# Weight remainders of an fp32 decoder trunk: GpSimd's subtractions replaced by a negation on ScalarE and an accumulating DMA

## The chip, the cores and the metric

The kernel runs on one NeuronCore of one Trainium2 chip. The metric is the device time of one execution in microseconds (us), lower is better. The engines are named as in the profile: PE is TensorE (PEld its weight load), ACT is ScalarE, DVE is VectorE, POOL is GpSimd, SP is SyncE.

## The reference

The model is a two-layer decoder trunk on x of 512 tokens by 1024 features, all in float32. Its six sub-layers are, in order: FFN, attention, FFN, FFN, a gated linear recurrence (HGRN2), FFN.

```python
def swiglu(x, w1, w3, w2):                       # w1, w3: 1024 x 2816, w2: 2816 x 1024
    return (jax.nn.silu(x @ w1) * (x @ w3)) @ w2

for l in range(DEPTH):                           # DEPTH = 2
    h = swiglu(x, ffn_w1[l, 0], ffn_w3[l, 0], ffn_w2[l, 0])
    x = layer_norm(DEEPNORM_ALPHA * x + 0.5 * h, ln_g[l, 0], ln_b[l, 0])
    h = hybrid_attention(...) if l % 2 == 0 else hgrn2(...)   # x @ w_in, a mixer, @ w_out
    x = layer_norm(DEEPNORM_ALPHA * x + h, ln_g[l, 1], ln_b[l, 1])
    h = swiglu(x, ffn_w1[l, 1], ffn_w3[l, 1], ffn_w2[l, 1])
    x = layer_norm(DEEPNORM_ALPHA * x + 0.5 * h, ln_g[l, 2], ln_b[l, 2])
```

## The kernel before

**Split products.** Every float32 operand of a large product is held as two parts in the type fp32r: a rounded part "hi", and the remainder "lo", which is the operand less its rounded part. One product becomes three matmuls (`three`, L1506 to L1508): hi by hi, hi by lo, lo by hi.

**Slabs.** The weights come in 133 slabs of 1 MB (128 partitions by 2048 floats), numbered through the program: 25 in each FFN, 13 in attention, 20 in HGRN2. The text numbers them within their phase. A slab passes through a ring of three slots, and three tensors belong to a slot: `raw` (as loaded), `w_hi` and `w_lo`. Its way is

1. SP loads it into `raw` (`load_slab`, L531), once the slot's `raw` is free;
2. ACT rounds it, `w_hi <- raw` (`high`, L757), once it has landed and PE has left the slot's last weights (`w_free`); it counts `hi_ready`;
3. POOL forms `w_lo <- raw - w_hi` in four pieces of 128x512 (`low`, L694) and counts `lo_ready`. For the first two slabs of the program DVE does this;
4. PE waits for `lo_ready` and multiplies.

After step 3 the slot's `raw` is free for the next load. Each engine runs its instructions strictly in program order, and the order is written out by hand.

**FFN.** Slabs 0 to 20 alternate between w1 and w3 (gate and up projection, `up`). They use two of the three slots by turns, because the third holds halves of two w2 slabs for Strassen's scheme: per round p of four, seven products `P1` to `P7` of half-size blocks stand between four `up` calls (order `up` 4p+4, P1, P2, `up` 4p+5, P6, P5, `up` 4p+6, P7, P3, `up` 4p+7, P4). Their sums and remainders are made on DVE and ACT (L790, L1060), not on POOL. Slab 21 (w2, `down`), 22 (w3, `up`), 23 and 24 (w2, `last_downs`) end the phase one after another. In the last two, PE turns the first normalised token tiles for the next phase (`turn`, L1530), ACT rounds them (`turn_high`, L762), DVE forms their remainder (`turn_low`, L1015) and then adds further pieces of the output (`add_piece`, L1116), for which PE waits by `y_added` before it starts the next phase. Slabs 0, 1 and 2 of the next phase are rounded in the midst of this.

**Attention and HGRN2.** Projection work is cut in quarters, which fill the time of PE between the small products of the mixer. In attention, ACT copies turned probabilities out of PSUM (`probs_first_bank`, L887) for the product with the values (L1789).

Of the kernel before, what the change touches and what calls it, by code (L numbers as in the profile page):

```python
# [25 lines left out]
F32 = mybir.dt.float32  # L26
F32R = mybir.dt.float32r
ALU = mybir.AluOpType
ACT = mybir.ActivationFunctionType
# [10 lines left out]
SLAB = 2048  # L40
RING = 3
# [165 lines left out]
def build_trunk(nc, x_in, w1, w3, w2, ln_g, ln_b, aw_in, sinks, aw_out, hw_in, hnorm, hw_out, lbs_in, out,  # L207
# [23 lines left out]
    with ExitStack() as ctx:  # L231
# [3 lines left out]
        def sem(name):  # L235
            return ctx.enter_context(nc.semaphore(name))
# [122 lines left out]
        hi_ready = sem("hi_ready")  # L359
        lo_ready = sem("lo_ready")  # L360
        up1_done = sem("up1_done")
        up3_done = sem("up3_done")
# [86 lines left out]

        raw_free, w_free, raw_loads = {}, {}, {}  # L450
        last_raw, last_w, n_loads = {}, {}, [0] * RING
        for n, ph in enumerate(phases):
# [3 lines left out]
            for i, name in enumerate(names):  # L456
# [6 lines left out]
                raw_loads[s] = 16 * n_loads[slot]  # L463
                last_raw[slot] = lo_ready, s + 1
                if name is None and (i < UPS or i == UPS + 1):
# [59 lines left out]
        def _(sp):  # L525
# [7 lines left out]
            def load_even(n, f, p, src):  # L533

                if p:
                    sp.wait_ge(right_lo_ready, right_count(f, p - 1, "T2"))
                else:
                    sp.wait_ge(lo_ready, bases[n][0] + 3)
                sp.dma_start(raw[:, spare_slot[n], :].rearrange("p (c n) -> p c n", n=D), src).then_inc(even_landed, 16)
# [106 lines left out]
        def _(pool):  # L646
# [42 lines left out]
            def low(s):  # L689

                pool.wait_ge(hi_ready, s + 1)
                for part in range(4):
                    cols = slice(part * SLAB // 4, (part + 1) * SLAB // 4)
                    op = pool.tensor_tensor(w_lo[:, slot_of[s], cols], raw[:, slot_of[s], cols],  # L694
                                            w_hi[:, slot_of[s], cols].bitcast(F32), ALU.subtract)
                op.then_inc(lo_ready, 1)

# [54 lines left out]
        def _(act):  # L752
            def high(s):
                act.wait_ge(raw_landed[slot_of[s]], raw_loads[s])
                if w_free[s]:
                    act.wait_ge(*w_free[s])
                act.activation(w_hi[:, slot_of[s], :], raw[:, slot_of[s], :], ACT.Copy).then_inc(hi_ready, 1)  # L757

            def turn_high(turn, t):
# [743 lines left out]
        def _(pe):  # L1503
# [30 lines left out]
            def up(s, G, done, freed, b0):  # L1534

                pe.wait_ge(lo_ready, s + 1)
                for j in range(2):
                    pe.wait_ge(freed, 2 * G - 1 + j)
                    features(bank[b0 + j], slot_of[s], j, slice(0, T)).then_inc(done, 1)
# [24 lines left out]
            def begin(n, first_two):  # L1564
# [15 lines left out]
                else:  # L1580
                    if phases[n - 1][0] != "ffn":
                        turn(n, 0)
                        turn(n, 1)
                    pe.wait_ge(lo_ready, bases[n][0] + 1)
                    pe.wait_ge(y_added, FREE_AT_START + 8 * K - 2)
# [3 lines left out]
                first_two(0, 0, (0, 1))  # L1589
                pe.wait_ge(lo_ready, bases[n][0] + 2)  # L1590
                if n:
# [27 lines left out]
            def down_quarter(s, K, H, t, banks, last=False, odd=False):  # L1619

                slot = slot_of[s]
                if t == 0:
                    pe.wait_ge(lo_ready, s + 1)
                    pe.wait_ge(h_lo_done, 2 * H + 2)
# [11 lines left out]
            def end_mixer(s, K, H):  # L1636
# [11 lines left out]

                pe.wait_ge(lo_ready, s + 2)
                pe.wait_ge(h_lo_done, 2 * H + 2)  # L1650
# [6 lines left out]
            def last_downs(n, s, K, H):  # L1657
# [14 lines left out]

                pe.wait_ge(lo_ready, s + 1)
                pe.wait_ge(h_lo_done, 2 * H)
                pe.wait_ge(y_added, FREE_AT_START + 8 * K)
                part(0, (0, 1))
                pe.wait_ge(lo_ready, s + 2)
                pe.wait_ge(h_lo_done, 2 * H + 2)
# [44 lines left out]
            def projected(s, name, quarter, block):  # L1723
# [3 lines left out]
                if quarter == 0:  # L1727
                    pe.wait_ge(lo_ready, s + 1)
                if half == 0:
# [224 lines left out]
```

## Time and profile before

| | |
|---|---|
| median of 3 runs | 1950.18 us (1949.72 to 1950.34) |
| span of the profiled execution | 1948.8 us |
| what lies around it, median less span | 1.4 us |
| PE busy | 1928.0 us, 99% of the span |
| DVE, POOL, ACT busy | 1084.5, 898.8, 633.4 us |
| DMA: moved, engines' time | 185.45 MB, 28.5% for the loads' queue |
| granted TensorE clock, mean | 0.998 |

The span runs from the first to the last instruction of one execution taken by the hardware profiler. Its execution has no separate time of its own here; the median of the runs stands for it, and the difference of 1.4 us is taken as what lies around the span. "Busy" counts an engine's instructions, not its waits.

### The profile page before, as it was taken

Reading aid. Unit: us, or ns where it says so; the run is one execution under the profiler, and the core shown is the slowest. Engines: PE = TensorE matmul, PEld = TensorE weight load, DVE = VectorE, ACT = ScalarE, POOL = GpSimd, SP = SyncE. Lnnn points to the kernel's source line nnn. Section 1 sums busy time; section 2 is a strip of 40 time slices with the busy share of each in tenths; the row PEclk is TensorE's granted clock in tenths of the full one; section 3 lists DMA queues with packets and bytes.
Section 4 is the critical chain, followed back from the end, with each engine's and each line's share of the span. In section 5 each row is a group of like instructions: output and inputs, shape, how many; then the busy total and the mean of one; then the engine's idle time right before and its main releaser. Section 6 shows DMA issues by size and latency. Waiting matters only on the chain.

```text
span 1948.8 us, 26135 instructions
## 1 busy us (share of the span) xinstructions
PE 1928.0 (99%) x10793; PEld 1633.9 (84%) x10793; DVE 1084.5 (56%) x1620; ACT 633.4 (32%) x789; POOL 898.8 (46%) x596
## 2 busy tenths in 40 slices
PE   8999999999999999999999999999999999999997
PEld 8888888978788888888988888889988988888886
DVE  2755473555373665653465647265544675546655
ACT  3333232264423233322333323232233123323321
POOL 4453555533324455445445446444433345355544
PEclk9999999999999999999999999999999999999999
DMA  6232322321204333232423232322222222332321
GB/s 235 92 106 87 130 87 87 106 74 66 66 23 152 109 107 108 65 108 87 152 87 108 65 129 87 108 87 88 69 84 66 66 77 97 108 128 89 108 66 44
DMA packets 135590, 185.45 MB, mean 95 GB/s; under 512 B 3360, under 2 KB 119088, under 8 KB 135472
## 3 DMA queue, kind: packets, MB, share of 16 engines
q1 hardware_dynamic: 135312, 183.53, 28.5%
q8 instruction: 85, 1.39, 0.3%
q10 hardware_dynamic: 160, 0.26, 0.1%
q14 instruction: 33, 0.27, 0.0%
HBM read 181.42 MB, written 2.10 MB: 94 GB/s over the span
## 4 chain that ended last, share of the span: by engine, by line
PE 97%; DVE 2%; DMA 1%; ACT 0%; issue 0%; SPq 0%; POOL 0%; DVEq 0%; ACTq 0%
PE psum L1506 31%; PE psum L1507 30%; PE psum L1508 30%; PE psum L1816 2%; PE psum L1757 1%; PE psum L1530 1%; PE psum L1789 1%; PE psum L1770 1%; DMA raw<-in_ffn_w 1%; PE psum L1844 0%; PE psum L1847 0%; PE psum L1834 0%; DVE xt_lo L1015 0%; DVE arena L1212 0%; ACT w_hi L757 0%
## 5 line engine op out<-in xcount | busy, mean ns | idle before, releaser
L694 POOL TENSOR_TENSOR w_lo<-raw,w_hi 128x512 fp32r<-128x512 f32 x524 | 848.8, 1652 | 922.4 <-ACT w_hi L757 897.8
L1506 PE MATMUL psum<-xt_hi,w_hi 128*128 128x512 f32 (+1 forms) x1824 | 675.0, 370 | 2.2 <-DVE w_lo L1372 0.9
L1507 PE MATMUL psum<-xt_lo,w_hi 128*128 128x512 f32 (+1 forms) x1824 | 670.8, 368 | 0.0
L1508 PE MATMUL psum<-xt_hi,w_lo 128*128 128x512 f32 (+1 forms) x1824 | 670.7, 368 | 0.0
L1506 PEld LDWEIGHTS psum<-xt_hi,w_hi 128*128 128x128 f32 x1824 | 343.8, 188 | 65.3 <-issue 4.5
L1508 PEld LDWEIGHTS psum<-xt_hi,w_lo 128*128 128x128 f32 x1824 | 343.8, 189 | 57.1
L1507 PEld LDWEIGHTS psum<-xt_lo,w_hi 128*128 128x128 f32 x1824 | 343.9, 189 | 55.9
L757 ACT ACTIVATE w_hi<-raw 128x2048 fp32r<-128x2048 f32 x132 | 251.7, 1911 | 345.4 <-PE psum L1508 343.5
L1076 DVE SCALAR_TENSOR_TENSOR x<-psum,x 128x512 f32<-128x512 f32 x224 | 145.6, 684 | 131.5 <-PE psum L1508 128.3
L771 ACT ACTIVATE gate<-psum 128x512 f32<-128x512 f32 x88 | 52.5, 598 | 307.9 <-PE psum L1508 307.9
L1506 PE MATMUL psum<-w_hi,xt_hi 128*128 128x256 f32 (+2 forms) x448 | 139.8, 312 | 0.0
L1116 DVE SCALAR_TENSOR_TENSOR x<-psum,x 128x512 f32<-128x512 f32 x124 | 83.0, 687 | 100.8 <-PE psum L1508 100.5
L1508 PE MATMUL psum<-w_hi,xt_lo 128*128 128x256 f32 (+2 forms) x448 | 136.6, 305 | 0.0
L1507 PE MATMUL psum<-w_lo,xt_hi 128*128 128x256 f32 (+2 forms) x448 | 136.6, 305 | 0.0
L1506 PE MATMUL psum<-w_hi,a_hi 128*128 128x512 f32 x336 | 132.1, 393 | 0.9 <-DVE x L1116 0.9
L1506 PE MATMUL psum<-w_hi,h_hi 128*128 128x512 f32 x336 | 132.8, 395 | 0.0
L1507 PE MATMUL psum<-w_lo,a_hi 128*128 128x512 f32 x336 | 132.3, 394 | 0.0
L1507 PE MATMUL psum<-w_lo,h_hi 128*128 128x512 f32 x336 | 132.2, 394 | 0.0
L1508 PE MATMUL psum<-w_hi,h_lo 128*128 128x512 f32 x336 | 130.7, 389 | 0.0
L1508 PE MATMUL psum<-w_hi,a_lo 128*128 128x512 f32 x336 | 130.5, 388 | 0.0
L1060 DVE TENSOR_TENSOR w_lo<-raw_odd,w_hi 128x1024 fp32r<-128x1024 f32 x48 | 59.1, 1231 | 109.6 <-ACT w_hi L790 109.6
L1023 DVE TENSOR_TENSOR hid<-psum,gate 128x512 f32<-128x512 f32 x48 | 33.2, 691 | 148.9 <-PE psum L1508 148.0
(178 smaller groups left out, 2147.1 us busy)
## 6 DMA issues: line engine op xcount, KB each, us to landing
raw<-in_ffn_w SPq DMA_DIRECT2D x115, 1024.0 KB, 5.4
raw_odd<-in_ffn_w SPq DMA_DIRECT2D x16, 1024.0 KB, 5.1
raw<-in_hgrn_w_in SPq DMA_DIRECT2D x16, 1024.0 KB, 5.5
raw<-in_attn_w_in SPq DMA_DIRECT2D x9, 1024.0 KB, 6.2
raw<-in_attn_w_out SPq DMA_DIRECT2D x4, 1024.0 KB, 4.9
raw<-in_hgrn_w_out SPq DMA_DIRECT2D x4, 1024.0 KB, 5.0
lng<-in_ln_g SPq DMA_DIRECT2D x6, 512.0 KB, 4.3
lnb<-in_ln_b SPq DMA_DIRECT2D x6, 512.0 KB, 5.4
```

The source lines that it names most:

```text
L694: op = pool.tensor_tensor(w_lo[:, slot_of[s], cols], raw[:, slot_of[s], cols], w_hi[:, slot_of[s], cols].bitcast(F32), ALU.subtract)
L757: act.activation(w_hi[:, slot_of[s], :], raw[:, slot_of[s], :], ACT.Copy).then_inc(hi_ready, 1)
L771: act.activation(gate[:, j, :], bank[j][:], ACT.Silu).then_inc(gate_done, 1)
L1023: dve.tensor_tensor(dst[:, j, :], bank[2 + j][:], gate[:, j, :], ALU.mult).then_inc(hid_done, 1)
L1060: dve.tensor_tensor(lo, right_source(n, name), hi.bitcast(F32), ALU.subtract).then_inc(right_lo_ready, 1)
L1076: dve.scalar_tensor_tensor(out=x_piece(row, t, half), in0=bank[b0 + t][:], scalar=weight / ALPHA, in1=x_piece(row, t, half), op0=ALU.mult, ...
L1116: dve.scalar_tensor_tensor(out=part, in0=banks[k % len(banks)][:], scalar=weight / ALPHA, in1=part, op0=ALU.mult, op1=ALU.add).then_inc(y_ ...
L1506: pe.matmul(out_, w[0], xs[0], start=first, stop=False)
L1507: pe.matmul(out_, w[0], xs[1], start=False, stop=False)
L1508: return pe.matmul(out_, w[1], xs[0], start=False, stop=last)
L1530: mm = pe.transpose(bank[4 + 2 * (t % 2) + b][:, c * P:(c + 1) * P], x[:, t, (4 * b + c) * P:(4 * b + c + 1) * P], ident[:])
L1816: mm = pe.matmul(out_, ks[:, g % 2, h, keys], rhs, start=True, stop=True)
```

## The change

From slab 2 on, ACT writes two tensors from `raw`: `w_hi` as before, and right behind it `w_lo`, the same copy with a scale of -1. POOL subtracts no more. It waits for the negated part and issues one DMA of 1 MB from `raw` to `w_lo`, both in SBUF, that adds what it reads to what stands there. The landing of this DMA (a semaphore for each slot, `lo_landed`) takes the place of `lo_ready` in every wait: PE's, and SP's before it loads the slot's `raw` again. Slabs 0 and 1 stay as they were.

```diff
             def low(s):
 
-                pool.wait_ge(hi_ready, s + 1)
-                for part in range(4):
-                    cols = slice(part * SLAB // 4, (part + 1) * SLAB // 4)
-                    op = pool.tensor_tensor(w_lo[:, slot_of[s], cols], raw[:, slot_of[s], cols],
-                                            w_hi[:, slot_of[s], cols].bitcast(F32), ALU.subtract)
-                op.then_inc(lo_ready, 1)
+                pool.wait_ge(negated, s - 1)
+                pool.dma_start(w_lo[:, slot_of[s], :], raw[:, slot_of[s], :],
+                               accum_op=ALU.add).then_inc(lo_landed[slot_of[s]], 16)
...
                 act.activation(w_hi[:, slot_of[s], :], raw[:, slot_of[s], :], ACT.Copy).then_inc(hi_ready, 1)
+                if s >= 2:
+                    act.activation(w_lo[:, slot_of[s], :], raw[:, slot_of[s], :], ACT.Copy,
+                                   scale=-1.0).then_inc(negated, 1)
...
-                last_raw[slot] = lo_ready, s + 1
+                if s < 2:
+                    lo_done[s] = lo_ready, s + 1
+                else:
+                    n_added[slot] += 1
+                    lo_done[s] = lo_landed[slot], 16 * n_added[slot]
+                last_raw[slot] = lo_done[s]
...
-                pe.wait_ge(lo_ready, s + 1)
+                pe.wait_ge(*lo_done[s])
```

The last pair of lines stands for all of PE's waits for a slab.

**The end of an FFN on ACT.** Slabs 21 to 24 are rounded here (L757, in the changed kernel L761), between the gates (L771, now L778) and the rounding of the hidden values (L797, now L804). Before:

```order
L757 ACTIVATE w_hi<-raw 128x2048 [waits product_done,raw_landed2]
L771 ACTIVATE gate<-psum 128x512 [waits hid_done,up1_done] x2
L757 ACTIVATE w_hi<-raw 128x2048 [waits up3_done,raw_landed0]
L757 ACTIVATE w_hi<-raw 128x2048 [waits up1_done,raw_landed1]
L797 ACTIVATE h_hi<-hid_odd 128x512 [waits y_done,hid_done] x2
L757 ACTIVATE w_hi<-raw 128x2048 [waits y_done,raw_landed2]
```

and now:

```order
L761 ACTIVATE w_hi<-raw 128x2048 [waits product_done,raw_landed2]
L763 ACTIVATE w_lo<-raw 128x2048
L778 ACTIVATE gate<-psum 128x512 [waits hid_done,up1_done] x2
L761 ACTIVATE w_hi<-raw 128x2048 [waits up3_done,raw_landed0]
L763 ACTIVATE w_lo<-raw 128x2048
L761 ACTIVATE w_hi<-raw 128x2048 [waits up1_done,raw_landed1]
L763 ACTIVATE w_lo<-raw 128x2048
L804 ACTIVATE h_hi<-hid_odd 128x512 [waits y_done,hid_done] x2
L761 ACTIVATE w_hi<-raw 128x2048 [waits y_done,raw_landed2]
L763 ACTIVATE w_lo<-raw 128x2048
```

Behind each rounding pass now stands the pass that writes `w_lo`; slab 23's rounding comes behind slab 22's negation.

**The passage from an FFN to the next phase on ACT.** Slab 0 and slab 1 of the next phase, then the first two token tiles (L762, now L769), then slab 2. Before:

```order
L757 ACTIVATE w_hi<-raw 128x2048 [waits up3_done,raw_landed0]
L757 ACTIVATE w_hi<-raw 128x2048 [waits first_down_of_two,raw_landed1]
L762 ACTIVATE xt_hi<-psum 128x4x128 [waits turn_done] x4
L757 ACTIVATE w_hi<-raw 128x2048 [waits y_done,raw_landed2]
L762 ACTIVATE xt_hi<-psum 128x4x128 [waits turn_done] x4
```

and now:

```order
L761 ACTIVATE w_hi<-raw 128x2048 [waits up3_done,raw_landed0]
L763 ACTIVATE w_lo<-raw 128x2048
L761 ACTIVATE w_hi<-raw 128x2048 [waits first_down_of_two,raw_landed1]
L763 ACTIVATE w_lo<-raw 128x2048
L769 ACTIVATE xt_hi<-psum 128x4x128 [waits turn_done] x4
L761 ACTIVATE w_hi<-raw 128x2048 [waits y_done,raw_landed2]
L763 ACTIVATE w_lo<-raw 128x2048
L769 ACTIVATE xt_hi<-psum 128x4x128 [waits turn_done] x4
```

The rounding of the turned token tiles now stands behind two passes of slab 1, not one.

**The steady part of an FFN on POOL.** Here POOL holds nothing but the remainders. Before, three slabs in the steady state:

```order
L694 TENSOR_TENSOR w_lo<-raw,w_hi 128x512 [waits hi_ready]
L694 TENSOR_TENSOR w_lo<-raw,w_hi 128x512 x3
L694 TENSOR_TENSOR w_lo<-raw,w_hi 128x512 [waits hi_ready]
L694 TENSOR_TENSOR w_lo<-raw,w_hi 128x512 x3
L694 TENSOR_TENSOR w_lo<-raw,w_hi 128x512 [waits hi_ready]
L694 TENSOR_TENSOR w_lo<-raw,w_hi 128x512 x3
```

and now POOL's rows from slab 2 of the first FFN to slab 2 of attention:

```order
L699 DMA w_lo<-raw 128x2048 [waits negated,lo_ready,masks_step]
L699 DMA w_lo<-raw 128x2048 [waits negated] x23
L705 TENSOR_TENSOR rstd<-vareps,neghalf 128x1 [waits var_ready] x2
L699 DMA w_lo<-raw 128x2048 [waits negated]
L705 TENSOR_TENSOR rstd<-vareps,neghalf 128x1 [waits var_ready] x2
L699 DMA w_lo<-raw 128x2048 [waits negated,ln_done]
```

Each four subtractions have become one DMA; the two powers for the layer norm (`rstd`) keep their places among them.

## Rows read from the trace of the kernel before

**Rows 1.** The page, part 1: busy time, share of the span, instructions of each engine.

```profile
PE 1928.0 (99%) x10793; PEld 1633.9 (84%) x10793; DVE 1084.5 (56%) x1620; ACT 633.4 (32%) x789; POOL 898.8 (46%) x596
```

**Rows 2.** Waits of PE: line, releaser, total us, times, longest.

```profile
PE psum L1574 <- DMA x<-in_x: 4.6, 2, 3.9
...
PE psum L1825 <- DVE arena L1212: 0.3, 1, 0.3
```

**Rows 3.** The page, part 5: groups, busy us, mean ns, idle before, releaser.

```profile
L694 POOL TENSOR_TENSOR w_lo<-raw,w_hi 128x512 fp32r<-128x512 f32 x524 | 848.8, 1652 | 922.4 <-ACT w_hi L757 897.8
...
L757 ACT ACTIVATE w_hi<-raw 128x2048 fp32r<-128x2048 f32 x132 | 251.7, 1911 | 345.4 <-PE psum L1508 343.5
```

**Rows 4.** The page, parts 3 and 6: DMA queues; issues, KB each, us to landing.

```profile
q1 hardware_dynamic: 135312, 183.53, 28.5%
...
q10 hardware_dynamic: 160, 0.26, 0.1%
...
raw<-in_attn_w_out SPq DMA_DIRECT2D x4, 1024.0 KB, 4.9
```

**Rows 5.** DMA answer, issues by line: the one copy from SBUF to SBUF.

```profile
gate<-gate ACTq DMA_DIRECT2D x2, 128.0 KB, 6.7
```

**Rows 6.** Timeline, end of the first FFN, ACT: start us, us, instruction, idle before.

```profile
310.77 1.92 ACT L757 ACTIVATE w_hi<-raw 128x2048 fp32r<-128x2048 f32 x1 [15.37 <-PE psum L1508]
...
322.08 3.71 ACT L757 ACTIVATE w_hi<-raw 128x2048 fp32r<-128x2048 f32 x2
```

**Rows 7.** Timeline, the same place, PE weight loads (PEld).

```profile
321.17 0.19 PEld L1506 LDWEIGHTS psum<-w_hi,h_hi 128*128 128x128 f32 x1
332.15 0.19 PEld L1506 LDWEIGHTS psum<-xt_hi,w_hi 128*128 128x128 f32 x1
```

**Rows 8.** Timeline, slab 9 of the first FFN, ACT.

```profile
123.44 1.90 ACT L757 ACTIVATE w_hi<-raw 128x2048 fp32r<-128x2048 f32 x1
```

**Rows 9.** Timeline, slab 9, PE weight loads.

```profile
132.93 0.19 PEld L1506 LDWEIGHTS psum<-w_hi,h_hi 128*128 128x128 f32 x1
138.42 0.19 PEld L1506 LDWEIGHTS psum<-xt_hi,w_hi 128*128 128x128 f32 x1
```

**Rows 10.** Timeline, right remainder made between, DVE.

```profile
125.34 1.22 DVE L1060 TENSOR_TENSOR w_lo<-raw,w_hi 128x1024 fp32r<-128x1024 f32 x1
```

**Rows 11.** Timeline, slab 3 of the first FFN, ACT.

```profile
37.08 3.72 ACT L757 ACTIVATE w_hi<-raw 128x2048 fp32r<-128x2048 f32 x2
```

**Rows 12.** Timeline, slab 3, PE weight loads.

```profile
48.42 0.19 PEld L1506 LDWEIGHTS psum<-xt_hi,w_hi 128*128 128x128 f32 x1
```

**Rows 13.** Timeline, first FFN to attention, ACT.

```profile
359.95 1.92 ACT L757 ACTIVATE w_hi<-raw 128x2048 fp32r<-128x2048 f32 x1 [12.73 <-PE psum L1508]
361.77 1.07 ACT L762 ACTIVATE xt_hi<-psum 128x512 fp32r<-128x512 f32 x2
363.94 1.09 ACT L762 ACTIVATE xt_hi<-psum 128x512 fp32r<-128x512 f32 x2 [1.10 <-PE psum L1530]
```

**Rows 14.** Timeline, first FFN to attention, DVE.

```profile
364.57 1.29 DVE L1015 TENSOR_TENSOR xt_lo<-psum,xt_hi 128x512 fp32r<-128x512 f32 x2 [0.89 <-ACT xt_hi L762]
365.77 1.28 DVE L1116 SCALAR_TENSOR_TENSOR x<-psum,x 128x512 f32<-128x512 f32 x2
```

**Rows 15.** Timeline, first FFN to attention, PE weight loads.

```profile
367.12 0.19 PEld L1506 LDWEIGHTS psum<-xt_hi,w_hi 128*128 128x128 f32 x1 [0.47 <-POOL w_lo L694]
```

**Rows 16.** Timeline, second FFN to third, ACT.

```profile
926.73 1.92 ACT L757 ACTIVATE w_hi<-raw 128x2048 fp32r<-128x2048 f32 x1 [12.73 <-PE psum L1508]
```

**Rows 17.** Timeline, second FFN to third, PE weight loads.

```profile
939.65 0.19 PEld L1506 LDWEIGHTS psum<-xt_hi,w_hi 128*128 128x128 f32 x1
```

**Rows 18.** Timeline, attention, ACT.

```profile
416.02 1.90 ACT L757 ACTIVATE w_hi<-raw 128x2048 fp32r<-128x2048 f32 x1
417.90 0.60 ACT L887 ACTIVATE arena<-psum 128x512 f32<-128x512 f32 x1
```

**Rows 19.** Timeline, attention, PE weight loads.

```profile
418.65 1.51 PEld L1789 LDWEIGHTS psum<-arena 128*64 128x64 f32 x28 [0.33 <-issue]
```

More of the change, by code:

```diff
@@ L360, in build_trunk @@
         lo_ready = sem("lo_ready")
+        negated = sem("negated")
+        lo_landed = [sem(f"lo_landed{i}") for i in range(RING)]
         up1_done = sem("up1_done")
@@ L448, in right_sum_count @@
             return 4 * (NP * f + p) + RIGHT_SUMS.index(name) + 1
-        raw_free, w_free, raw_loads = {}, {}, {}
-        last_raw, last_w, n_loads = {}, {}, [0] * RING
+        raw_free, w_free, raw_loads, lo_done = {}, {}, {}, {}
+        last_raw, last_w, n_loads, n_added = {}, {}, [0] * RING, [0] * RING
         for n, ph in enumerate(phases):
@@ L537, in load_even @@
                 else:
-                    sp.wait_ge(lo_ready, bases[n][0] + 3)
+                    sp.wait_ge(*lo_done[bases[n][0] + 2])
                 sp.dma_start(raw[:, spare_slot[n], :].rearrange("p (c n) -> p c n", n=D), src).then_inc(even_landed, 16)
@@ L1583, in begin @@
                         turn(n, 1)
-                    pe.wait_ge(lo_ready, bases[n][0] + 1)
+                    pe.wait_ge(*lo_done[bases[n][0]])
                     pe.wait_ge(y_added, FREE_AT_START + 8 * K - 2)
@@ L1589, in begin @@
                 first_two(0, 0, (0, 1))
-                pe.wait_ge(lo_ready, bases[n][0] + 2)
+                pe.wait_ge(*lo_done[bases[n][0] + 1])
                 if n:
@@ L1622, in down_quarter @@
                 if t == 0:
-                    pe.wait_ge(lo_ready, s + 1)
+                    pe.wait_ge(*lo_done[s])
                     pe.wait_ge(h_lo_done, 2 * H + 2)
@@ L1647, in quarter @@
                         mm.then_inc(y_done, 1)
-                pe.wait_ge(lo_ready, s + 2)
+                pe.wait_ge(*lo_done[s + 1])
                 pe.wait_ge(h_lo_done, 2 * H + 2)
@@ L1671, in part @@
                     return mm
-                pe.wait_ge(lo_ready, s + 1)
+                pe.wait_ge(*lo_done[s])
                 pe.wait_ge(h_lo_done, 2 * H)
@@ L1676, in last_downs @@
                 part(0, (0, 1))
-                pe.wait_ge(lo_ready, s + 2)
+                pe.wait_ge(*lo_done[s + 1])
                 pe.wait_ge(h_lo_done, 2 * H + 2)
@@ L1727, in projected @@
                 if quarter == 0:
-                    pe.wait_ge(lo_ready, s + 1)
+                    pe.wait_ge(*lo_done[s])
                 if half == 0:
```

## The prediction

> **What bounds the kernel now.** I read busy times first, then who waits, then single slabs. PE is busy for 1928.0 of 1948.8 us [rows 1], so the span is PE's work, and only what PE waits for can give time back. The waits of PE come in ten rows from 4.6 down to 0.3 us, 10.3 us in all, and none of them names POOL; the longest is for x at the start [rows 2]. POOL's 848.8 us of subtractions [rows 3] are therefore all hidden, and a change that frees POOL can win next to nothing. What can be lost is each slab's margin: the time from the end of its rounding pass (L757) to the moment PE wants it.
>
> **The margins.** PE's need is the first weight load behind the wait.
>
> - Slab 21 of an FFN: rounded at 310.77 + 1.92 = 312.69, wanted at 321.17: 8.48 us [rows 6, 7].
> - Slab 22: two passes merged start at 322.08, the first ends at 323.99, wanted at 332.15: 8.16 us [rows 6, 7].
> - Slabs 9, 13 and 17: 125.34 to 138.42: 13.08 us [rows 8, 9].
> - Slab 3 of the first FFN, behind a late start: 39.00 to 48.42: 9.42 us [rows 11, 12].
> - Slab 1 of an FFN behind an FFN: 928.65 to 939.65: 11.00 us [rows 16, 17].
>
> I took the same difference for every slab. Of the others none is under 12 us, except slab 2 of the first FFN (11.9); most in an FFN have 16 to 19 us and those of the mixers 20 to 40.
>
> **What is removed.** 524 subtractions, 848.8 us of POOL [rows 3], all under PE. Worth 0: PE's work is the cover, before and after.
>
> **What is added on ACT.** 131 passes of 128x2048. The rounding pass of the same size takes 1.911 us [rows 3], so I take 1.91: 250 us on an engine that is busy for 633.4 us [rows 1]. The passes cost something only where ACT's next instruction is urgent. In the steady part of an FFN it is not. The right block that DVE finishes at 126.56 is wanted by PE at 132.93, 6.4 us later [rows 9, 10], and I found no smaller margin there for what ACT or DVE make: 0. Two places have less.
>
> *From an FFN to the next phase.* Slab 1's pass starts at 359.95, and the turned token tiles are rounded from 361.77 on [rows 13]. They now start 1.91 later, at 363.68; the four passes of 0.53 need the second tile turned only for the third, which starts at 364.7 rather than 363.94. DVE makes four remainders at a pitch of 0.60, first from 364.3, so it ends them near 366.7, where it went on to the next additions at 365.77 [rows 14]. These end 0.9 later than their 367.05, and PE, which started at 367.12 [rows 15], waits for them: 0.9 us. Three such passages (behind FFNs 1, 2 and 3 of 4): **2.7 us**. Behind the mixers the token tiles come over 1 us after the negation: 0.
>
> *In attention.* A rounding pass from 416.02 stands right before the copy of probabilities at 417.90, which ends at 418.50 [rows 18]. PE loads 28 weights in 1.51 us from 418.65; the first 12 belong to the unit before, so the copy is wanted at 419.3 [rows 19]. Its margin of 0.75 against a delay of 1.91 leaves 1.15. The same pattern comes again with a gap of 0.1 (1.05), and once with a margin of 1.6 (0.3): **2.5 us**. In HGRN2 the copies have 2.0 us or more of margin where the whole 1.91 meets them: 0.
>
> **What is added on DMA.** The trace has no accumulating DMA, so its time D from issue to landing is bounded from both sides.
>
> - Below: a plain load of 1 MB with the longest rows lands in 4.9 us [rows 4]. The new DMA reads source and destination, so it can't be shorter.
> - Above: the one SBUF-to-SBUF copy takes 6.7 us for 128 KB [rows 5]. Its queue took 0.1% of 16 engines for 0.26 MB [rows 4], 31 us of engine time, or 7.8 us on each of 16 engines for 1 MB (0.1% is rounded, so this is rough). Read twice, with some 5.7 us of fixed time, that gives 21 us.
> - Chosen: the loads' queue took 28.5% of 16 x 1948.8 us for 183.53 MB [rows 4], which is 3.2 us per MB slab and leaves about 2.0 us fixed of the usual 5.2. Two reads give 2 x 3.2 + 2.0 = 8.4. Loads hold near 30% of the engines' time, and slab 24's load falls on slab 22's DMA, so I take **D = 9**. It is nearer the loads than the small copy, because the copy's queue waited long before its few packets moved.
>
> The budget of D is the margin less the 1.91 of the negation.
>
> - Slabs 21 and 22: 6.6 and 6.25. The round of slab 22 is gated by the gates, before PE reaches slab 21, so a stall at slab 21 (2.4) also widens slab 22's budget: together 9 - 6.25 = 2.75, and four FFNs give **11.0 us**.
> - Slab 3 of the first FFN: budget 7.5, **1.5 us**.
> - Slab 1 of an FFN behind an FFN, and of HGRN2: 9.1, and 10.0 once PE is 0.9 late at the passage: 0.
> - Slabs 9, 13, 17: 11.2: 0. All others have 10 or more: 0.
> - Behind slab 22's DMA stands slab 23's, issued two passes later; it is wanted only 10.9 us after slab 22: 0.
> - `raw` comes free later, by D + 1.91 less the four subtractions of 1652 ns on average [rows 3]: 4.3 us. Two slabs lie between, and the loads that I followed (22 to 26) still land before ACT wants them: 0.
> - POOL's `rstd` powers lose their queue behind the subtractions: a gain that PE doesn't see, 0.
>
> **Sum.** 11.0 + 1.5 + 2.7 + 2.5 = 17.7. Against the profiled 1948.8 this is a span of 1966.5; with the 1.4 us that lie between span and median, **1968 us**.
>
> **A rule against the change.** By the rows a plain 1 MB transfer has 3.2 us of data time [rows 4], which I doubled. The Trainium skill (Collectives: The Full Stack, The bandwidth ceiling) says the same of the adding DMA: it is slower for its two source reads on one ring, not for the addition. With the figure of its page DMA: Bandwidth & Descriptors (Anatomy of one DMA), 2.0 us plus the bytes at 436 GB/s, an estimate of D would be 2.0 + 2 x 2.4 = 6.8; the sum would then be 4 x 0.55 + 5.2, or 1958 us. No row here shows which of the two holds.
>
> **The rivals.**
>
> *The accumulation is short and ACT's passes are all that is left.* With D from 4.9 to 7.0, slabs 21 and 22 cost 0 to 3 us and slab 3 nothing: 1950.2 + 5.2 + 0 to 3 = 1955 to 1958. For it speaks 4.9 us of a plain load [rows 4]; against it, the second read. The 6.8 us worked out from the pages of the Trainium skill falls here, with 1958. 0.15.
>
> *The accumulation is slow.* Every us beyond 9 costs 4 us at slabs 21 and 22, and from 11.2 on another 12 at slabs 9, 13 and 17. At D = 12: 23.0 + 4.5 + 9.6, about 4 at slab 24, 6 at the first slabs of phases, 5.2 on ACT: 2003. At D = 21 two slots no longer cover a slab. Of four slabs in a round (budgets 17.6, 14.4, 11.2, 17.1) a stall shortens the next, and the sum settles at 13 us, times 16 rounds: 210, with 60 at slabs 21 and 22 near 2230. For it speaks the 6.7 us of the small copy [rows 5]. 0.25.
>
> *Nothing is lost.* If D stays under 6.25 and the 0.9 and 1.15 us of ACT's delay are made up by DVE and PE (a margin that is 1 us wider than I read at each of the six places decides it), the time is 1950: within 0.2%. 0.08.
>
> *It is faster.* If DVE is slowed by POOL's subtractions beside it, DVE's chain at the passages gets shorter without them, and PE's waits for it shrink. PE's waits other than for x at the start come to 10.3 - 4.6 = 5.7 us [rows 2], so at best 1945, and only with D under 6.25 and no delay from ACT. 0.02.
>
> *The forecast*, D from 7 to 11: 0.50, with 1958 at one end; at D = 11 the sum is 19 + 3.5 + 2 + 5.2, 1980.
>
> **How the numbers follow.** A change below 0.2% (3.9 us) can't be told from none here. Slower takes the forecast, the slow accumulation and nearly all of the first rival: 0.50 + 0.25 + 0.13 = 0.88; same takes 0.08 + 0.02 = 0.10; faster 0.02. The range for 8 in 10 goes from 1955, at ACT's delays alone, to 2020, D of about 13, leaving a tenth on each side. The forecast's own range is 1958 to 1980.
>
> **What would show it.** Right: DMA of 1 MB from `raw` to `w_lo` landing in 8 to 10 us; waits of PE for it of about 2 us at slab 21 of each FFN, none at slab 9; a PE wait of about 1 us for `add_piece` at three passages and two of about 1 us for the copy in attention; PE's busy time unchanged, a granted clock near 1. Wrong: D beyond 11, then waits in every round of an FFN; a stall long enough that the clock falls; waits of ACT for late loads; or an issue of the DMA that holds POOL for microseconds.

## The result and the profile after

The changed kernel takes 1971.51 us (median of 4 runs, 1969.73 to 1973.32), the kernel before beside it 1949.95 us (4 runs). The ratio is 1.0112, with a 95% interval of 1.0099 to 1.0124: 22 us slower. The profiled execution has a time of 1970.05 us and a span of 1968.3 us, against 1948.8 before; the 19.5 us between the two spans are what is looked for below. Two of the four executions (1972.98 and 1973.32 us) are some 3 us longer than the profiled one, at a mean granted clock of 0.996 instead of 0.997; they have no profile, so what they lose beyond it was not seen.

The page after, parts 1, 3, 5 and 6: busy times; the DMA queues; the two passes on ACT and POOL's issues with busy us, mean ns and idle time before; DMA issues with us from issue to landing. They answer to [rows 1, 3, 4].

```profile
PE 1933.5 (98%) x10793; PEld 1635.3 (83%) x10793; DVE 983.7 (50%) x1620; ACT 858.5 (44%) x920; POOL 162.4 (8%) x203
...
q0 software_dynamic: 18864, 137.37, 35.4%
q1 hardware_dynamic: 135312, 183.53, 27.8%
...
L761 ACT ACTIVATE w_hi<-raw 128x2048 fp32r<-128x2048 f32 x132 | 252.2, 1911 | 357.5 <-PE psum L1515 335.8
...
L763 ACT ACTIVATE w_lo<-raw 128x2048 fp32r<-128x2048 f32 x131 | 249.0, 1901 | 0.0
L699 POOL DMA_DIRECT2D w_lo<-raw x131 | 112.0, 855 | 1637.6 <-ACT w_lo L763 1586.7
...
w_lo<-raw POOLq DMA_DIRECT2D x131, 1024.0 KB, 7.7
```

POOL lost 736 us of busy time and ACT gained 225. Neither shows in the time, since PE sets it. The new DMA lands in 7.7 us (median), not 9. It raises the bytes moved from 185 to 323 MB: a second queue with 35.4% of the engines' time stands beside the loads' 27.8%.

Who waits now, on PE and once on ACT (total us, times, longest), to be held against [rows 2]:

```profile
PE psum L1823 <- ACT arena L862: 5.8, 1, 5.8
PE psum L1513 <- DMA w_lo<-raw: 5.4, 3, 2.0
PE psum L1581 <- DMA x<-in_x: 4.1, 1, 4.1
PE psum L1513 <- DVE x L1123: 3.3, 4, 0.9
PE psum L1796 <- issue: 1.4, 2, 0.8
...
ACT w_hi L761 <- DMA raw<-in_ffn_w: 16.0, 5, 5.2
```

The second and the fifth row are new; the fifth is attention, where PE comes to the turned probabilities. The first was 0.7 us before, the fourth 0.9 in one wait, and the last 1.9 in one. The longest wait of PE does not name the new DMA at all, but ACT, in HGRN2.

To place the loss I laid PE's weight loads of the two traces side by side, instruction by instruction (the order on PE is the same), and noted where the changed kernel falls further behind:

| Place | Falls behind by, us | Sum | Predicted |
|---|---|---|---|
| slabs 21 and 22 of the four FFNs | 0.60+0.45, 0.61+0.44, 0.56+0.50, 0.59+0.42 | 4.2 | 11.0 |
| passages behind FFNs 1, 2, 3 | 0.81, 0.80, 0.81 | 2.4 | 2.7 |
| attention | 0.36, 1.01, 0.89, 0.27, 0.61 | 3.1 | 2.5 |
| slab 3 of the first FFN | 0 | 0 | 1.5 |
| slab 3 of FFNs 2, 3 and 4 | 2.38, 2.39, 1.79 | 6.6 | 0 |
| HGRN2, first product behind slab 3's passes (L1823) | 5.10 | 5.1 | 0 |
| right behind it, PE at half clock | 1.4 | 1.4 | 0 |

That makes 22.8. The start takes back 0.6, two waits in HGRN2 that shrink take back 1.25, and the rest goes in tenths: 19.5.

**The passage** from the first FFN to attention, timeline after, ACT, DVE and PEld (start us, us, instruction; in brackets idle before), against [rows 13 to 15]:

```profile
362.06 1.90 ACT L763 ACTIVATE w_lo<-raw 128x2048 fp32r<-128x2048 f32 x1
363.86 2.04 ACT L769 ACTIVATE xt_hi<-psum 128x512 fp32r<-128x512 f32 x4
...
366.87 1.28 DVE L1123 SCALAR_TENSOR_TENSOR x<-psum,x 128x512 f32<-128x512 f32 x2
...
368.22 0.19 PEld L1513 LDWEIGHTS psum<-xt_hi,w_hi 128*128 128x128 f32 x1 [1.28 <-issue]
```

The four token passes now run together from 363.86 instead of in two pairs, DVE's additions start at 366.87 instead of 365.77, and PE stands 1.28 us before 368.22, where it stood 0.47. The row of before puts those 0.47 us down to POOL [rows 15]. They were not POOL's: in a run further down in which POOL subtracts nothing and the passes are moved, they are there again.

```profile
366.68 0.19 PEld L1526 LDWEIGHTS psum<-xt_hi,w_hi 128*128 128x128 f32 x1 [0.47 <-issue]
```

**The burst at the start of a phase.** When the last tile of a layer norm is done, SP issues the two loads of the next norm's parameters (512 KB each) and then two slabs. In the changed kernel POOL issues slab 2's accumulation in the same microsecond. DMA issues of such a moment at the start of the second FFN, with median us to landing; first before (window from 589.0 to 591.6), then after (592.5 to 594.5):

```profile
raw<-in_ffn_w SPq DMA_DIRECT2D x2, 1024.0 KB, 9.9
lng<-in_ln_g SPq DMA_DIRECT2D x1, 512.0 KB, 5.2
lnb<-in_ln_b SPq DMA_DIRECT2D x1, 512.0 KB, 6.1
```

```profile
raw<-in_ffn_w SPq DMA_DIRECT2D x2, 1024.0 KB, 15.5
w_lo<-raw POOLq DMA_DIRECT2D x1, 1024.0 KB, 11.7
lng<-in_ln_g SPq DMA_DIRECT2D x1, 512.0 KB, 5.1
lnb<-in_ln_b SPq DMA_DIRECT2D x1, 512.0 KB, 6.2
```

The parameters land as before. The two slab loads take 15.5 us instead of 9.9 (slab 3's own 13.7 instead of 8.7, slab 4's 17.3 instead of 11.2), and the accumulation 11.7. What follows, timeline after, SPq, ACT, POOL and PEld:

```profile
593.65 1.79 SPq L538 DMA_DIRECT2D raw<-in_ffn_w  x2
...
607.37 1.92 ACT L761 ACTIVATE w_hi<-raw 128x2048 fp32r<-128x2048 f32 x1 [4.11 <-DMA raw<-in_ffn_w]
609.19 1.90 ACT L763 ACTIVATE w_lo<-raw 128x2048 fp32r<-128x2048 f32 x1
...
611.39 0.86 POOL L699 DMA_DIRECT2D w_lo<-raw  x1 [17.46 <-ACT w_lo L763]
...
621.28 0.19 PEld L1513 LDWEIGHTS psum<-xt_hi,w_hi 128*128 128x128 f32 x1 [2.41 <-DMA w_lo<-raw]
```

ACT waits 4.11 us for slab 3. Its accumulation, issued at 611.39, lands 9.9 us later, and PE waits 2.41 us. While it is under way, the loads of the left and right halves for Strassen's products land, at 613.9 and 618.2, and slab 4's accumulation is issued at 615.4.

In HGRN2 the same late load does something else. Timeline after, SPq, ACT and PEld, and then two stretches of the windows (us, busy time of each engine, granted clock, DMA share, GB/s):

```profile
1310.03 1.06 SPq L538 DMA_DIRECT2D raw<-in_hgrn_w_in  x2
...
1324.40 1.91 ACT L761 ACTIVATE w_hi<-raw 128x2048 fp32r<-128x2048 f32 x1 [4.26 <-DMA raw<-in_hgrn_w_in]
1326.22 1.89 ACT L763 ACTIVATE w_lo<-raw 128x2048 fp32r<-128x2048 f32 x1
1328.13 1.28 ACT L862 ACT_TABLE_LOAD   x1
1329.42 1.09 ACT L862 ACTIVATE arena<-psum 128x512 f32<-128x512 f32 x2
...
1330.56 1.79 PEld L1823 LDWEIGHTS psum<-arena 128*64 128x64 f32 x32 [5.99 <-ACT arena L862]
```

```profile
1327.20:1334.00 6.80, 3.44 (x39) 3.32 (x40) 1.39 (x3) 6.77 (x6) 0.86 (x1) 0.50 0.89 207
1334.00:1341.00 7.00, 7.00 (x82) 6.83 (x82) 4.59 (x6) 0.67 (x2) 0.84 (x1) 1.00 0.98 173
```

PE does not want slab 3 here. It wants two copies of the mixer's values (`arena`, L862), and on ACT these stand behind slab 3's two passes. Slab 3's load landed 14.4 us after its issue (8.4 before), so ACT sat at L761 with the urgent copies queued behind it. PE waited 5.99 us, until 1330.56. Within this wait, at 1327.2, the granted clock fell to 0.50, and it stayed there until 1334.

### The profile page after: what moved, and what is told of

The parts are those of the page before. It is cut to its first block, busy times and chain, and to the rows that moved or that the text cites. A ratio compares the mean times of both kernels' runs of the same rounds, so it can differ in the third digit from the quotient of the medians.

```text
span 1968.3 us, 25873 instructions
## 1 busy us (share of the span) xinstructions
PE 1933.5 (98%) x10793; PEld 1635.3 (83%) x10793; DVE 983.7 (50%) x1620; ACT 858.5 (44%) x920; POOL 162.4 (8%) x203
## 3 DMA queue, kind: packets, MB, share of 16 engines
q0 software_dynamic: 18864, 137.37, 35.4%
q1 hardware_dynamic: 135312, 183.53, 27.8%
## 4 chain that ended last, share of the span: by engine, by line
PE 85%; DMA 7%; DVE 4%; ACT 3%; issue 1%; SPq 0%; POOL 0%; DVEq 0%; ACTq 0%
PE psum L1513 27%; PE psum L1514 26%; PE psum L1515 26%; DMA raw<-in_ffn_w 3%; DMA w_lo<-raw 2%; PE psum L1823 2%; ACT w_lo L763 1%; ACT w_hi L761 1%; PE psum L1764 1%; DMA raw<-in_attn_w_in 1%; DMA raw<-in_hgrn_w_in 1%; DVE x L1305 1%; PE psum L1796 1%; PE psum L1777 1%; DVE xt_lo L1022 1%
## 5 line engine op out<-in xcount | busy, mean ns | idle before, releaser
L761 ACT ACTIVATE w_hi<-raw 128x2048 fp32r<-128x2048 f32 x132 | 252.2, 1911 | 357.5 <-PE psum L1515 335.8
L763 ACT ACTIVATE w_lo<-raw 128x2048 fp32r<-128x2048 f32 x131 | 249.0, 1901 | 0.0
L699 POOL DMA_DIRECT2D w_lo<-raw x131 | 112.0, 855 | 1637.6 <-ACT w_lo L763 1586.7
L778 ACT ACTIVATE gate<-psum 128x512 f32<-128x512 f32 x88 | 52.1, 593 | 244.4 <-PE psum L1515 244.4
```

Of the source, the lines that this page charges most:

```text
L699: pool.dma_start(w_lo[:, slot_of[s], :], raw[:, slot_of[s], :], accum_op=ALU.add).then_inc(lo_landed[slot_of[s]], 16)
L763: act.activation(w_lo[:, slot_of[s], :], raw[:, slot_of[s], :], ACT.Copy, scale=-1.0).then_inc(negated, 1)
L778: act.activation(gate[:, j, :], bank[j][:], ACT.Silu).then_inc(gate_done, 1)
```

## The experiments

Each run stands beside runs of the kernel before on the same chip; these had medians from 1949.3 to 1949.65 us. Places are found as in the table above.

### ACT's passes alone, and the DMA alone

The first kernel keeps POOL's subtractions, and ACT writes the negation to a spare tensor of bytes that nobody reads (`arena` is 384 columns shorter to make room). POOL waits for it only ahead of the last quarter of its subtractions.

```diff
+                if s >= 2:
+                    act.wait_ge(negated, s - 2)
+                    act.activation(scratch[:], raw[:, slot_of[s], :], ACT.Copy, scale=-1.0).then_inc(negated, 1)
```

> The kernel before, with one ACT pass of 128x2048 more behind each rounding pass from slab 2 on (a negated copy that nobody uses, written to a spare buffer as uint8; it also waits for the pass before it); POOL subtracts as before and waits for that pass only ahead of its last quarter. The output stays the reference's. Theory A (the loss of 19.5 us in the span has three places: ACT's passes ahead of urgent work, 5.5 us; the accumulation's length at slabs 21 and 22, 4.2 us; the burst of transfers that the layer norm's end releases, 11.7 us at slab 3 of FFNs 2 to 4 and of HGRN2): only the first place is left, so 1955 to 1956, with PE lagging 0.8 us more at each of three passages and about 3 us more through attention. Rival B (ACT's longer queue is behind the late slab 3 as well): 1960 to 1967.

Measured: 1955.6 us (1954.96 to 1956.45), ratio 1.0031 [1.0021, 1.0042]. The passages cost 0.81 each and attention about 2.8; slabs 21 and 22 and slab 3 cost nothing. So the two terms on ACT are confirmed apart from the DMA. HGRN2's L1823 costs 0.7 with no late load: the negation itself, ahead of the urgent copies, which I had put at 0.

The second kernel drops the negation on ACT. The DMA adds to what `w_lo` still holds (zeros at first in slot 2), so the products are not the reference's.

```diff
-                if s >= 2:
-                    act.activation(w_lo[:, slot_of[s], :], raw[:, slot_of[s], :], ACT.Copy,
-                                   scale=-1.0).then_inc(negated, 1)
...
-                pool.wait_ge(negated, s - 1)
+                pool.wait_ge(hi_ready, s + 1)
```

> The changed kernel without the negation on ACT: the DMA adds raw to whatever the slot's w_lo holds (zero at first in slot 2), so the remainders are wrong and so is the output; the accumulating DMAs stand as they do, each issued 1.9 us earlier. Theory A: no loss at the passages and in attention; slabs 21 and 22 have 8.2 us for a DMA of 7 to 7.7: 0 to 1 us; the burst still makes slab 3 late, by 2.4 - 1.9 = 0.5 us in three FFNs and 5.1 - 1.9 = 3.2 us in HGRN2: 1955 in all. Rival C (the traffic as such, 137 MB more, slows loads and PE wherever it is): well over 1960, with PE lagging in the steady rounds too.

Measured: 1960.04 us (1958.61 to 1960.79), 1.0052 [1.0037, 1.0067]. Passages, attention and slabs 21 and 22 lose nothing, but slab 3 costs 1.84, 1.86 and 2.15 in FFNs 2 to 4 and HGRN2 3.62. Behind the waits in HGRN2 and in FFN 4 come stretches at half clock, of 6.8 and 3.4 us, which cost some 2.3 and 1.6 more. The part of the loss that I had not predicted comes with the DMA and not with the passes. My expectation, 1955, was too low: the 1.9 us that slab 3 gained without the negation did not take its waits away, and I had no price for the clock.

### The addition left out of the DMA

The DMA copies `raw` over the negated part instead of adding to it, so `w_lo` is not the remainder. Everything else is the changed kernel.

```diff
-                pool.dma_start(w_lo[:, slot_of[s], :], raw[:, slot_of[s], :],
-                               accum_op=ALU.add).then_inc(lo_landed[slot_of[s]], 16)
+                pool.dma_start(w_lo[:, slot_of[s], :], raw[:, slot_of[s], :]).then_inc(lo_landed[slot_of[s]], 16)
```

> The changed kernel with the addition left out of the DMA: it copies raw to w_lo, same bytes, same issue, same waits; the remainders are wrong, and so is the output. Theory D (the accumulation's time is that of two reads): packets of 8192 bytes take about 320 ns, not 640, and it lands in 6.9 - 2.6 = 4.3 us where it is undisturbed, 4.5 to 5.5 in the median; nothing is lost at slabs 21 and 22, and half of the burst's 11.7 us; ACT's 5.5 stay: 1959 to 1963. Rival E (the addition itself, or the conversion to fp32r, sets the pace): it lands in 6.5 to 7.7 us and the time stays at 1969 to 1972.

Measured: 1958.03 us (1955.72 to 1959.1), 1.0041 [1.0026, 1.0056]. The page of this run, the queue and the issues:

```profile
q0 software_dynamic: 18864, 137.37, 18.4%
...
w_lo<-raw POOLq DMA_DIRECT2D x131, 1024.0 KB, 4.2
```

With the same packets and bytes the queue takes 18.4% instead of 35.4%. That is 0.184 x 1957.4 / 131 = 2.75 us of every engine for a slab, against 0.354 x 1968.3 / 131 = 5.32. So adding costs nearly twice what copying costs, and D falls from 7.7 to 4.2. Slabs 21, 22 and 3 of the FFNs wait no more. The run leaves out the second read and the addition (with its conversion to fp32r) together, so it doesn't show which of them takes the time. The rule of the Trainium skill (Collectives: The Full Stack, The bandwidth ceiling), that the adding DMA is slower for its two source reads, agrees with these two rows, but they don't prove it. HGRN2 still loses 3.5 us (0.7 of it by the negation alone), and 2.4 more at half clock behind it, since there the copy too joins the burst and ACT waits 2.63 us for slab 3.

### Two halves, one behind the other

POOL issues the accumulation of columns 0 to 1023, waits for its landing, and issues the rest.

```diff
+                for half in range(2):
+                    cols = slice(half * SLAB // 2, (half + 1) * SLAB // 2)
+                    halves_added[slot_of[s]] += 1
+                    pool.dma_start(w_lo[:, slot_of[s], cols], raw[:, slot_of[s], cols],
+                                   accum_op=ALU.add).then_inc(lo_landed[slot_of[s]], 16)
+                    if not half:
+                        pool.wait_ge(lo_landed[slot_of[s]], 16 * halves_added[slot_of[s]])
```

> The changed kernel with each accumulation in two DMAs of 0.5 MB, the second issued when the first has landed; the output stays the reference's. Each takes about 1.8 us fixed and 2.6 us of data, so the two land 9 us behind the first's issue, the D that the prediction had assumed, against 7.7. Theory A: each us of D costs 1 us in each of four FFNs at slab 22 and 1 us at slab 3 of FFNs 2 to 4 and of HGRN2, so 1.3 x 8 = 10 us more: 1979 to 1984; slabs 9, 13 and 17 still lose nothing. Rival F (the waits at slabs 3, 21 and 22 come from the loads in the queue, not from the accumulation's length): 1970 to 1974.

Measured: 1999.95 us (1997.02 to 2003.06), 1.0258 [1.0243, 1.0274]; a miss. A half lands in 4.7 us (median). From the issue of the first to the landing of the second it takes 9.3 to 9.6 us at slabs 21, near the D that I had assumed, but 10.3 in the median and 17.4 to 18.8 at slab 2 behind a layer norm. Slabs 21 cost 2.99, 3.29, 3.18 and 3.00, where the prediction's margin of 6.6 gives 2.8 for such a D, and slab 3 of the first FFN, which cost nothing before, costs 4.57. Slab 2 of FFNs 2 to 4, which I had not counted, costs 2.8 to 3.0 in each, 8.8 together. The other thing that I had missed is the clock. Windows of this run around two of the waits, slab 21 of the first FFN and slab 3 of the first FFN:

```profile
325.00:336.00 11.00, 8.36 (x30) 6.48 (x29) 1.62 (x3) 7.80 (x5) 1.70 (x2) 0.84 0.74 181
45.00:56.00 11.00, 6.81 (x22) 5.15 (x21) 1.23 (x1) 1.54 (x2) 2.42 (x3) 0.72 0.79 164
```

The mean granted clock is 0.84 and 0.72 there. The run has seven stretches at half clock, of 6.8 us once and 3.4 us six times. Each begins within one of PE's waits of 2.8 to 4.6 us or at most 1.5 us behind it, and together they cost some 11 us beyond the waits.

### What a long wait of PE costs

Is that the DMA traffic or the wait itself? The kernel before, with no accumulating DMA anywhere, gets 5, 6, 7 and 8 further subtractions ahead of slab 9's in FFNs 1 to 4, so that PE waits for POOL once in each.

```diff
+                for _ in range(again.get(s, 0)):
+                    n_again[0] += 1
+                    pool.tensor_tensor(w_lo[:, slot_of[s], :SLAB // 4], raw[:, slot_of[s], :SLAB // 4],
+                                       w_hi[:, slot_of[s], :SLAB // 4].bitcast(F32), ALU.subtract).then_inc(once_more, 1)
+                    pool.wait_ge(once_more, n_again[0])
```

> The kernel before, with 5, 6, 7 and 8 further subtractions of 128x512 ahead of the four of slab 9, in FFNs 1, 2, 3 and 4. By the rows of before slab 9 has 13.1 us from its rounding to PE's need, of which four subtractions of 1.65 take 6.6; so PE should wait there for about 1.8, 3.4, 5.1 and 6.7 us, 17.0 in all. Theory J (a PE wait of three us or more is followed by a stretch at half clock, which costs a further 1.7 to 3.4 us each): three such stretches, 1949.3 + 17.0 + 5 to 10 = 1971 to 1976. Rival (a wait costs its own length; the half-clock stretches seen before belong to something else, such as the DMA bursts): 1966, and no stretch at half clock behind these four waits.

Measured: 1998.67 us (1998.03 to 1999.52), 1.025 [1.0236, 1.0264]. Waits of PE, and the windows of the first of the four: the wait, what follows it, and what follows that.

```profile
PE psum L1516 <- POOL w_lo L704: 39.5, 4, 11.9
```

```profile
138.00:146.70 8.70, 0.80 (x4) 0.33 (x2) 4.45 (x4) 1.06 (x1) 8.54 (x7) 0.71 0.00 0
146.70:152.00 5.30, 5.25 (x12) 4.14 (x13) 0.00 (x0) 0.00 (x0) 4.93 (x4) 0.50 0.80 264
152.00:157.00 5.00, 5.00 (x23) 4.13 (x22) 0.69 (x1) 0.00 (x0) 0.00 (x0) 1.00 0.98 347
```

The further subtractions, each made to wait for the one before it, took 14.4 us for five and not 8.3, so the waits were longer than planned: PE falls behind by 8.3, 9.6, 10.9 and 12.2 us at them. The question is answered all the same. No DMA runs in the first window (share 0.00), the clock falls in it, and PE is busy all through the second at 0.50, with 12 matmuls in 5.3 us where the third has 23 in 5.0. Behind the four waits PE loses a further 2.4, 1.5, 2.4 and 1.7 us. So the half clock comes with the wait and needs no DMA traffic: here a wait of 8 to 12 us costs its length and some 2 us more.

The runs give no sharp boundary for it. Behind the 2.4 us at slab 3 in the changed kernel the clock stays at 1, behind 2.2 us in FFN 4 of the run with the DMA alone it falls, and behind one of the waits of 3.0 us with the serial halves it does not.

### The burst taken apart

SP issues the loads of the layer norm's parameters some slabs later; nothing else changes in the program. Two things change in time: 1 MB is gone from the burst, and the loads of slabs 3 and 4 no longer stand behind parameters that wait for the end of the layer norm.

```diff
                     load_slab(s0 + 2, up_slab(a, 1))
-                    load_params(n)
...
                     load_slab(s0 + 5, up_slab(b, 2))
+                    load_params(n)
...
-                        if s == RING:
+                        if s == RING + 3:
                             load_params(n)
```

> The changed kernel with one change on SP: the loads of the layer norm's parameters, which wait for the end of the layer norm before, stand three weight loads later in SP's order (in an FFN behind slab 5, in a mixer ahead of slab 6 instead of slab 3), so that slabs 3 and 4 are loaded as soon as their raw is free. The output stays the reference's. Theory G (the waits at slab 3 of FFNs 2 to 4 and of HGRN2 come from the burst that starts at the end of the layer norm, in which the loads of slabs 3 and 4 share the DMA engines with slab 2's accumulation and the parameters): ACT no longer waits for slab 3's load, PE doesn't wait at slab 3, and 11.7 us and the 1.4 us of half clock behind the HGRN2 wait come back: 1957 to 1960. Rival H (slab 3 is late because its own accumulation shares the engines with the w2 loads, which stay): 1966 to 1972.

> The same move of the parameter loads made in the kernel before. All theories: PE waited for no load there, so nothing comes back: 1949 to 1951. If it were faster by over 0.2%, the burst cost something before already.

Measured: 1956.97 us (1956.2 to 1958.2), 1.004 [1.0026, 1.0054], for the changed kernel, and 1949.36 us, 1.0001 [0.9991, 1.001], for the same move in the kernel before. The move by itself is worth nothing; on the changed kernel it brings 14.5 us. Slab 3's load of the second FFN, timeline of the changed kernel with the move:

```profile
585.34 0.37 SPq L538 DMA_DIRECT2D raw<-in_ffn_w  x1
```

It is issued 8.3 us earlier than without the move (593.65) and lands in 5.3 us, before slab 2's accumulation starts at 592.1. So the move takes the overlap of the two away as well as the parameters, and the run doesn't tell how much either is worth. All waits at slab 3 of the FFNs are gone and there is no half clock; L1823 is back at 0.7, as with ACT's passes alone. The rest stands unchanged: 4.2 at slabs 21 and 22, 2.4 at the passages, 2.8 in attention (the 0.36 at its start went too).

### ACT's passes moved behind what is urgent

On top of the last kernel, the negation of slab 1 stands behind the first two token tiles at a passage, and in attention negations stand behind the copies of probabilities.

```diff
-                        high(s0 + FFN_RING + 1)
+                        high(s0 + FFN_RING + 1, late=True)
...
                 turn_high(turn, 0)
                 turn_high(turn, 1)
+                if late is not None:
+                    negate(late)
```

> As e5, and on ACT the negation of slab 1 of the next phase stands behind the first two token tiles at a passage from an FFN, and in attention each negation that a split puts ahead of the copy of probabilities stands behind it. The output stays the reference's. Theory A: the 2.4 us of the passages and about 2.5 of attention's 3.1 come back, and the accumulations issued up to 3 us later are not missed: 5 us under e5, 1953 to 1955; what is left are the 4.2 us at slabs 21 and 22. Rival I (the later accumulation of slab 1 becomes the next wait): no better than e5.

Measured: 1958.29 us (1955.7 to 1959.74), 1.0044 [1.0029, 1.0059]. Passages and attention lose nothing more, but the accumulation of slab 1 starts later and is now waited for in two of the three places, 1.89 and 1.78 us. Waits of PE in this run:

```profile
PE psum L1526 <- DMA w_lo<-raw: 3.1, 2, 1.6
```

Next, slabs 21 and 22 of each FFN were also negated and added in halves, both DMAs in flight.

```diff
+                for part in range(2 if halved(s) else 1):
+                    cols = slice(part * SLAB // 2, (part + 1) * SLAB // 2) if halved(s) else slice(0, SLAB)
+                    pool.wait_ge(negated, negated_count(s) + part)
+                    pool.dma_start(w_lo[:, slot_of[s], cols], raw[:, slot_of[s], cols],
+                                   accum_op=ALU.add).then_inc(lo_landed[slot_of[s]], 16)
```

> As e7, and for slabs 21 and 22 of each FFN the negation is cut in two passes of 128x1024, and each half's accumulation is issued as soon as its half is negated, without waiting for the other. The output stays the reference's. Theory A: the second half lands about 2.2 + 4.5 = 6.7 us behind the rounding pass instead of 8.8 or more, within the 8.2 us of margin, so PE stops waiting at slabs 21 and 22 and 4.2 us come back: 1949 to 1951, level with the kernel before, not ahead of it, since PE then waits for the same things as there. Rival J (the two halves share the engines with slab 24's load and slab 23's accumulation and land no earlier): 1953 to 1955.

Measured: 1957.97 us (1953.65 to 1960.39), 1.0038 [1.0025, 1.0051]. In the profiled execution (1953.68) the eight places cost 0 to 0.3 instead of 0.42 to 0.61, as meant, and slab 1 still costs 1.9 and 1.8. The other executions are up to 6.7 us longer than the profiled one: those of 1953.65 and 1953.68 have a mean granted clock of 0.998, those of 1957.97 to 1960.39 one of 0.996 or 0.997. That fits a stretch or two at half clock behind one of slab 1's waits, but only the execution of 1953.68 was profiled, so it is not shown.

### The tight slabs given back to POOL

Last, eleven slabs (21 and 22 of each FFN, and slab 1 of the three phases behind an FFN) are subtracted by POOL as before, without a negation. The other 120 are negated and accumulated, with the parameters' loads and attention's negations where the last kernels have them.

```diff
+                if s in subtracted:
+                    pool.wait_ge(hi_ready, s + 1)
+                    for part in range(4):
+                        cols = slice(part * SLAB // 4, (part + 1) * SLAB // 4)
+                        op = pool.tensor_tensor(w_lo[:, slot_of[s], cols], raw[:, slot_of[s], cols],
+                                                w_hi[:, slot_of[s], cols].bitcast(F32), ALU.subtract)
+                    op.then_inc(lo_ready, 1)
+                    return
```

> Eleven slabs (21 and 22 of each FFN, and slab 1 of the three phases behind an FFN) are subtracted by POOL again, with no negation; the other 120 keep negation and accumulating DMA. Loads of the layer norm's parameters stand three slabs later, and attention's negations behind the copies of probabilities, as in the two runs before. Theory H (the whole loss of the change stands at these slabs, at the slab-3 burst and at ACT's delays, and 120 accumulations elsewhere cost nothing): 1949 to 1951, no PE wait for w_lo over 0.5 us. Rival K (the accumulations that stay disturb runs here and there by late landings in bursts, as the spread from 1953.7 to 1960.4 of the run with two halves in flight suggests): a median over 1952 with runs that differ by more than 2 us, and granted clocks of 0.996 or 0.997 in the slower ones.

Measured: 1948.95 us (1948.33 to 1949.85, 11 runs), 0.9996 [0.9987, 1.0005]: level with the kernel before. Waits of PE in this run, and part 1 of its page:

```profile
PE psum L1606 <- DMA x<-in_x: 3.8, 1, 3.8
PE psum L1848 <- ACT arena L879: 1.4, 1, 1.4
PE psum L1538 <- DVE w_lo L1404: 0.9, 1, 0.9
```

```profile
PE 1928.2 (99%) x10793; PEld 1634.4 (84%) x10793; DVE 984.7 (51%) x1620; ACT 839.4 (43%) x909; POOL 208.6 (11%) x236
```

No wait for `w_lo` by DMA is left, the span is 1947.8 us, and the spread of the runs is gone. The 120 accumulations cost nothing, and POOL's 690 us of freed time bring nothing either: PE is busy for 1928.2 us, as in [rows 1].

## Why the prediction was right, and where only its sum was

**What bounds the kernel: right.** PE's busy time is the span, none of its waits named POOL, and the last experiment confirms it: with nine tenths of POOL's subtractions gone and no harm done elsewhere, the time is that of before.

**ACT's terms: right, but for HGRN2.** Passages 2.4 for 2.7 and attention 3.1 for 2.5, shown apart from the DMA by the first experiment (there 2.8 in attention; the 0.36 at its start comes with the DMA). HGRN2 was put at 0 and costs 0.7 by the negation alone.

**D: high by 1.3 in the median, and by 2 where it was priced.** I doubled the loads' data time to 6.4 us. By the queue's share it is 5.3, and the rest of the 7.7 is 2.4. At slabs 21 and 22 the eight accumulations land in 6.9 to 7.0 us: slab 24's load, for which I had added some time, did not lengthen slab 22's. The figure worked out from the page DMA: Bandwidth & Descriptors of the Trainium skill, 6.8 us, lies just under the shortest of the 131, 6.9.

**Slabs 21 and 22: mechanism right, term too large**, 4.2 for 11.0. With D at 7.0 the formula of the prediction, D less 6.25 for both, gives 0.75 for an FFN and 3.0 in all; measured is 1.05 for an FFN, so the margins were read right to 0.3 us, and the size of D made the error. The serial halves, at 9.3 to 9.6, lose 3.0 to 3.3 there, and the halves in flight, which land earlier, next to nothing. Slab 3 of the first FFN, 1.5, was 0 for the same reason.

**"The loads that I followed (22 to 26) still land before ACT wants them: 0": this step failed.** I had followed the loads at the end of an FFN and asked when they are issued. The ones that hurt are those of slab 3, behind the layer norm. They are issued 0.86 us behind the parameters' load in both kernels, and what changed is how long they take: 15.5 us for 9.9 (median of the two), with slab 2's accumulation issued in the same microsecond on a second queue. The accumulation is what does it: ACT's passes alone lose nothing at slab 3, the DMA alone does. The places measure 11.7 us; less the 0.7 that the negation alone costs in HGRN2, the late loads are worth 11.0, and 12.4 with the half clock behind them, more than half of the whole loss. Moving the parameters' loads, and with that slab 3's load ahead of the accumulation, takes it away.

**The sum of 17.7 against 19.5 is thus two errors that nearly cancel:** 8.3 too much at slabs 21, 22 and the first slab 3, and 13.1 missing, 12.4 at the bursts and 0.7 in HGRN2's copies, of which 3.3 came back in small gains elsewhere. That the total came out was luck, and the place named for most of it was not the right one. The text behind the sum had listed "waits of ACT for late loads" and "a stall long enough that the clock falls" as signs against it. Both occurred.

**The rivals.** "Short accumulation" had D right at its upper end for the places that it prices (6.9 to 7.0; the median over all is 7.7) and would have given 1958, which is what the changed kernel takes once the burst is gone (1957). "Slow accumulation" had D wrong. The serial halves show how steep that side is: 2000 us, where my own rates at 9.4, the D of slabs 21, give 1970 (4 x 3.15 at slabs 21 and 22, 1.9 at the first slab 3 and 5.2 on ACT), since they had no price for the clock and none for the bursts.

**Open.** Not shown are the share of the second read in the accumulation's time, what each of the two effects of moving the parameters' loads is worth, and what the longer executions of the changed kernel and of the two kernels with moved passes lose, which have no profile. That slab 1 behind the moved passes is waited for in two of three passages has its reason in PE's order: in the third FFN and in HGRN2 PE wants slab 1 5.7 us after it starts the phase (933.91 and 939.65, 1288.17 and 1293.91 in the kernel before), in attention 8.2 us after (366.68 and 374.91 in the run), just as it lands.

## What to carry to other kernels

An edit that takes work from an engine with slack wins nothing, and what it puts in its place is to be priced at the consumers with the smallest margin: here 11 of 131 slabs, a burst and a few copies on ACT made the whole loss. Giving those slabs back, with the parameters' loads and ACT's copies moved, removed it. For a new DMA list not only who waits for it, but what else is issued in the same few microseconds, and who is queued behind the wait for those transfers. A transfer's time read in a quiet stretch is no bound for a burst.

## What was not expected of the hardware

- With a long wait of PE comes a stretch at half clock that begins in the wait or up to 1.5 us behind it. It costs 1.4 us beyond the wait in the changed kernel (6 us of wait), and 1.5 to 2.4 in the run with waits of 8 to 12 us made by hand, without any DMA in the wait.
- An accumulating DMA of 1 MB within SBUF takes 5.32 us of all 16 engines, a copy of the same size 2.75. The accumulating DMA issued beside two loads of 1 MB made slab 3's load take 13.7 us instead of 8.7, and itself took 11.7. From issue to landing they take 7.7 and 4.2 us in the median, and 12.6 and 10.5 at most.
- POOL's issue of the accumulating DMA holds it for 855 ns, where the four subtractions held it for 4 x 1652 ns.
